# Layer-1 weights in 2 KB rows, q's transpose ahead of y's, and a reordered opening, in a two-layer hybrid encoder on eight cores

**Trace summary.** How to read it: one execution, slowest core, us unless ns; L and a number is a source line. 1 busy time by engine, 2 the same in 40 slices (tenths; PEclk the granted TensorE clock), 3 DMA queues, 4 the chain that set the end, 5 groups by cost and what they waited for, 6 DMA issues and landing times.

```text
span 687.6 us, 13724 instructions; the slowest of 8 cores (657.3 to 687.6 us)
## 1 busy us (share of the span) xinstructions
PE 576.4 (84%) x4343; PEld 319.2 (46%) x4343; DVE 372.8 (54%) x799; ACT 344.0 (50%) x698; POOL 123.8 (18%) x162
## 2 busy tenths in 40 slices
PE   0235889999999999997059599979999999999996
PEld 0233455445564555563034255535554545555553
DVE  1315435666665665665026555637665656665756
ACT  2123665354746464646026437445757464656550
POOL 6023111012021212121012022302020202030210
PEclk9997999999999999999569889999999999999999
DMA  8999996099939995959977939791836263562513
GB/s 150 204 200 199 172 168 129 13 188 176 222 56 174 194 188 115 147 109 152 65 97 176 189 67 205 153 195 40 177 55 188 66 154 88 128 119 67 101 40 108
DMA packets 115350, 93.35 MB, mean 136 GB/s; under 512 B 100176, under 2 KB 100560, under 8 KB 113360
## 3 DMA queue, kind: packets, MB, share of 16 engines
q1 hardware_dynamic: 108656, 60.49, 43.8%
q0 software_dynamic: 6624, 31.98, 28.1%
HBM read 79.35 MB, written 17.83 MB: 141 GB/s over the span
## 4 chain that ended last, share of the span: by engine, by line
PE 61%; DMA 17%; SPq 6%; DVE 5%; issue 5%; ACT 5%; POOL 1%; DVEq 0%; ACTq 0%; POOLq 0%
PE ps L449 32%; PE ps L549 13%; DMA sb_yT<-sb_y 8%; DMA sb_spare<-ada 5%; PE ps L518 4%; DMA sb_Qz<-sb_qx 4%; SPq L1603 3%; PE ps L420 3%; PE ps L537 3%; PE ps L437 1%; DVE sb_y L1160 1%; SPq L1582 1%; DVE sb_ssq L1096 1%; ACT sb_qsq L832 1%; SPq L1591 1%
## 5 line engine op out<-in xcount | busy, mean ns | idle before, releaser
L449 PE MATMUL ps<-sb_WA,sb_hT 128*128 128x512 bf16 x1232 | 290.8, 381 | 3.3 <-ACT sb_sg L791 1.2
L449 PEld LDWEIGHTS ps<-sb_WA,sb_hT 128*128 128x128 bf16 x1232 | 117.8, 98 | 126.3 <-issue 10.2
L549 PE MATMUL ps<-sb_Wout,sb_yT 128*128 128x512 bf16 x544 | 130.6, 384 | 36.6 <-DMA sb_yT<-sb_y 34.5
L850 ACT ACTIVATE sb_PT<-ps 128x512 bf16<-128x512 f32 x204 | 117.7, 594 | 57.2 <-PE ps L518 55.2
L1475 POOL TENSOR_TENSOR sb_wgt<-sb_sg,sb_rinv 128x512 f32<-128x512 bf16 x34 | 35.8, 1054 | 439.3 <-DVE sb_rinv L1150 439.3
L549 PEld LDWEIGHTS ps<-sb_Wout,sb_yT 128*128 128x128 bf16 x544 | 52.0, 98 | 92.7 <-issue 40.8
L1172 DVE TENSOR_TENSOR ps<-ps,sb_gate_bc 128x512 f32<-128x512 f32 x68 | 47.3, 695 | 83.3 <-PE ps L549 83.3
L518 PE MATMUL ps<-sb_Qz,sb_Kz 128*128 128x256 bf16 x408 | 75.8, 275 | 15.9 <-ACT sb_PT L850 8.9
L1460 POOL COPY sb_Kz<-sb_Kn 64x1536 bf16<-64x1536 bf16 (+1 forms) x40 | 55.9, 1396 | 35.2 <-DVE sb_Kn L1050 30.8
L518 PEld LDWEIGHTS ps<-sb_Qz,sb_Kz 128*128 128x128 bf16 x408 | 34.4, 98 | 42.6 <-issue 18.5
L1175 DVE TENSOR_TENSOR sb_xres<-ps,sb_xres 128x512 f32<-128x512 f32 x68 | 47.1, 692 | 7.1
(11 more groups left out here) (117 smaller groups left out, 594.1 us busy)
## 6 DMA issues: line engine op xcount, KB each, us to landing
x<-sb_xres SPq DMA_DIRECT2D x18, 512.0 KB, 4.6
sb_xres<-x SPq DMA_DIRECT2D x17, 512.0 KB, 4.5
out<-sb_xres SPq DMA_DIRECT2D x16, 512.0 KB, 3.1
sb_WB<-ada POOLq DMA_DIRECT2D x12, 512.0 KB, 11.4
sb_xres<-xin SPq DMA_DIRECT2D x12, 512.0 KB, 6.7
sb_Wout<-w_out POOLq DMA_DIRECT2D x4, 1024.0 KB, 35.4
sb_xres<-xin POOLq DMA_DIRECT2D x6, 512.0 KB, 54.9
sb_Wout<-ada POOLq DMA_DIRECT2D x4, 512.0 KB, 26.1
```

The costliest lines, as they stand in the source:

```text
L449: m = nc.tensor.matmul(o[:], lhsT=H[:, kc, i * 128:(i + 1) * 128], rhs=W[:, kc, :], start=(kc == 0), stop=(kc == 7))
L549: m = nc.tensor.matmul(o[:], lhsT=yT[i][:, c, :], rhs=Wout[:, hf, c, :], start=(c == 4), stop=(c == 3))
L850: nc.scalar.activation(out=PT[kv * 3 + r][:], in_=ps[3 + t % 2][:], func=AF.Exp).then_inc(s_pt, 1)
```

**Timings so far.**

| | value |
|---|---|
| median of 3 runs | 695.09 us (694.26 to 704.37) |
| the profiled execution: its time, and the span of its slowest core | 688.63 us, 687.6 us (core 2) |
| spans of cores 0 to 7 | 664.9, 659.6, 687.6, 657.3, 663.8, 659.1, 661.6, 676.0 us |
| TensorE, VectorE, ScalarE, GpSimd busy on core 2 | 84%, 54%, 50%, 18% |
| TensorE busy on core 3, 60 to 140 us (the opening after the first loads) | 71.3 of 80 us |
| TensorE busy on core 3, 470 to 560 us (layer 1 at full pace) | 88.9 of 90 us |
| a transpose of y by DMA, median from issue to landing | 3.1 us (62 of them) |
| software queue | 6624 packets, 31.98 MB written |
| its loads, counted from the page | 46, so 144 packets each: 128 rows and 16 |

**Computes.**

```python
def reference(x, c, ...):                       # x (2, 8192, 1024) float32
    cond = jax.nn.silu(c)
    for l in range(2):
        shift, scale, gate = split(cond @ w_ada[l] + b_ada[l], 3)
        h = _rms(x) * norm_gain[l]
        h = h * (1.0 + scale[:, None, :]) + shift[:, None, :]
        q, k, v, g_attn, u, v_gm, g_gm = split(h @ w_in[l])     # 1024 -> 2816
        # 8 query heads and 2 key/value heads of 64, band of +-128 tokens, ALiBi, sink, q and k normed
        attn = _windowed_gqa(q, k, v, q_gain[l], k_gain[l], sink[l])
        gm = _chunked_gmlp(u, v_gm, w_s[l], b_s[l])             # chunks of 128 tokens
        y = concatenate([attn * silu(g_attn), gm * silu(g_gm)])
        x = x + gate[:, None, :] * (y @ w_out[l])
    return x
```

**Change tried.** Layer 1's input and output weights lie in memory as 8 x 128 x n instead of 128 x 8 x n, and the load walks them as partition, k, n: eight rows of 4 x n bytes for each partition (2 KB for n = 512, 1 KB for kv) where there was one. Layer 0's weights stay as they were. Each load has a semaphore of its own. SyncE issues the transpose of q's next block ahead of the two of y in every step. The opening has another assignment of PSUM banks for q, k, v and the turned q (two of them go to banks 5 and 6), and another order on ScalarE and VectorE; the load of the gate's bias in the opening waits for one more event, the first attention gate.

```diff
-    w_in = {k: dram("w_" + k, [DEPTH, 128, 8, n], F32, IN) for k, (c, n) in SECS.items()}
+    w_in = {(0, k): dram("w0_" + k, [128, 8, n], F32, IN) for k, (c, n) in SECS.items()}
+    w_in.update({(1, k): dram("w1_" + k, [8, 128, n], F32, IN).rearrange("k p n -> p k n") for k, (c, n) in SECS.items()})
...
-    w_out = dram("w_out", [DEPTH, 2, 128, 8, 512], F32, IN)
+    w_out = [dram("w_out0", [2, 128, 8, 512], F32, IN)]
+    w_out.append(dram("w_out1", [2, 8, 128, 512], F32, IN).rearrange("h k p n -> h p k n"))
...
         def load_sec(l, k):
-            nc.gpsimd.dma_start(out=woff[l, k], in_=w_in[k][l]).then_inc(d_w[k], 16)
+            nc.gpsimd.dma_start(out=woff[l, k], in_=w_in[l, k]).then_inc(d_w[l, k], 16)
...
# TensorE, the opening
             turn(n2, 0, bC)
-            turn(n2, 1, bB)
+            turn(n2, 1, bD)
             qp(p0, 0, 5)
             qp(p0, 1, 6)
             k_proj(n2, bA)
-            v_proj(n2, bD)
+            v_proj(n2, bB)
             k_norm(n2, bA)
-            q_turn(p0, 0, bC)
-            qp(p1, 0, bB)
-            q_turn(p0, 1, bD)
-            qp(p1, 1, bC)
+            qp(p1, 0, bC)
+            q_turn(p0, 0, bD)
+            qp(p1, 1, bB)
+            q_turn(p0, 1, 5)
...
# VectorE, the opening
             v_place(n0, bC)
+            v_place(n1, bD)
+            normed(n2)
             k_place(n0, bB)
-            v_place(n1, bD)
             k_place(n1, bA)
-            normed(n2)
...
# SyncE, the opening
+            sy.wait_ge(s_rb, 1)
+            sy.wait_ge(s_sg, 1)
+            load_gate_bias(0)
             q_turn(p2, 0)
...
-        sy.wait_ge(s_rb, 1)
-        load_gate_bias(0)
         opening()
# SyncE, every step
             store(prev, 0)
+            q_turn(b, 0)
             y_turn(a, 0, 0)
             y_turn(a, 0, 1)
-            q_turn(b, 0)
             store(prev, 1)
```

More of the change, by code:

```diff
@@ L205, in build_program @@
     d_ada1 = [sem(f"d_ada1_{k}") for k in range(4)]
-    d_w = {k: sem("d_w" + k) for k in SECS}
-    d_wo = [sem(f"d_wo{h}") for h in range(2)]
+    d_w = {(l, k): sem(f"d_w{l}{k}") for l in range(DEPTH) for k in SECS}
+    d_wo = [[sem(f"d_wo{l}_{h}") for h in range(2)] for l in range(DEPTH)]
     s_eps, s_rbh, s_rbl, s_rb = sem("s_eps"), sem("s_rbh"), sem("s_rbl"), sem("s_rb")
@@ L416, in k_proj @@
                 W = woff[n.blocks[i0][0], "kv"]
-                pe.wait_ge(d_w["kv"], 16 * (n.blocks[i0][0] + 1))
+                pe.wait_ge(d_w[n.blocks[i0][0], "kv"], 16)
                 for kc in range(8):
@@ L444, in project @@
             W = woff[p.l, sec]
-            pe.wait_ge(d_w[sec], 16 * (p.l + 1))
+            pe.wait_ge(d_w[p.l, sec], 16)
             o = bank(bk)
@@ L546, in out @@
             for c in (4, 5, 6, 7, 0, 1, 2, 3):
-                pe.wait_ge(d_wo[hf], 16 * (p.l + 1))
+                pe.wait_ge(d_wo[p.l][hf], 16)
                 pe.wait_ge(*y_there(p, i, c // 4))
@@ L622, in opening @@
             ga(p0, 0, bA)
-            q_turn(p1, 0, bB)
+            q_turn(p1, 0, bD)
             score(p0, 0, 0, 2)
-            q_turn(p1, 1, bC)
+            q_turn(p1, 1, 6)
             score(p0, 0, 1, 0)
-            ga(p0, 1, bD)
+            ga(p0, 1, bC)
             score(p0, 0, 1, 1)
@@ L631, in opening @@
             weigh(p0, 0, 0)
-            ga(p1, 1, bC)
+            ga(p1, 1, bD)
             score(p0, 1, 0, 0)
@@ L902, in opening @@
             k_square(n0, bB)
+            square(n2)
+            scale(n2)
             k_square(n1, bA)
@@ L905, in opening @@
             k_scale(n1, bA)
-            square(n2)
-            scale(n2)
             q_square(p0, 0, 5)
@@ L913, in opening @@
             k_scale(n2, bA)
-            q_square(p1, 0, bB)
+            q_square(p1, 0, bC)
             prob(p0, 0, 0, 0)
             q_scale(p1, 0)
-            q_square(p1, 1, bC)
+            q_square(p1, 1, bB)
             q_scale(p1, 1)
@@ L926, in opening @@
             gate_attn(p0, 0, bA)
-            gate_attn(p0, 1, bD)
+            gate_attn(p0, 1, bC)
             gate_attn(p1, 0, bB)
-            gate_attn(p1, 1, bC)
+            gate_attn(p1, 1, bD)
             gate_gmlp(p0, 0, bA)
@@ L1283, in opening @@
             v_place(n0, bC)
+            v_place(n1, bD)
+            normed(n2)
             k_place(n0, bB)
-            v_place(n1, bD)
             k_place(n1, bA)
-            normed(n2)
             modulate(n2, 0, bC)
-            modulate(n2, 1, bB)
+            modulate(n2, 1, bD)
             q_reduce(p0, 0)
@@ L1292, in opening @@
             q_norm(p0, 0, 5)
+            v_place(n2, bB)
             q_norm(p0, 1, 6)
-            q_copy(p0, 0, bC)
-            v_place(n2, bD)
+            q_copy(p0, 0, bD)
             k_place(n2, bA)
-            q_copy(p0, 1, bD)
             q_reduce(p1, 0)
-            q_norm(p1, 0, bB)
+            q_copy(p0, 1, 5)
+            q_norm(p1, 0, bC)
             q_reduce(p1, 1)
-            q_norm(p1, 1, bC)
-            q_copy(p1, 0, bB)
-            q_copy(p1, 1, bC)
+            q_norm(p1, 1, bB)
+            q_copy(p1, 0, bD)
+            q_copy(p1, 1, 6)
             normed(n3)
@@ L1429, in load_wout @@
                 po.wait_ge(s_out, 35 + h)
-            nc.gpsimd.dma_start(out=Wout[:, h], in_=w_out[l, h]).then_inc(d_wo[h], 16)
+            nc.gpsimd.dma_start(out=Wout[:, h], in_=w_out[l][h]).then_inc(d_wo[l][h], 16)
         def load_x(n):
@@ L1721, in make_in_maps @@
         "hot": hot,
-        "w_out": np.ascontiguousarray(_rows(w_out).reshape(DEPTH, 128, 8, 2, 512).transpose(0, 3, 1, 2, 4)),
+        "w_out0": np.ascontiguousarray(_rows(w_out[0]).reshape(128, 8, 2, 512).transpose(2, 0, 1, 3)),
+        "w_out1": np.ascontiguousarray(w_out[1].reshape(8, 128, 2, 512).transpose(2, 0, 1, 3)),
         "mats": np.ascontiguousarray(np.stack([ident.astype(ml_dtypes.bfloat16), bd], axis=1)),
@@ L1726, in make_in_maps @@
     for k in SECS:
-        shared["w_" + k] = _rows(w_in[:, :, cols[k]])
+        shared["w0_" + k] = _rows(w_in[0][:, cols[k]])
+        shared["w1_" + k] = np.ascontiguousarray(w_in[1][:, cols[k]].reshape(8, 128, -1))
     nblk_seq = SEQ // 128
```

**Outcome.** New time over old: 0.9254, so faster.

| | before | after |
|---|---|---|
| median of 4 runs | 696.84 us (694.26 to 704.37) | 644.20 us (642.61 to 648.35) |
| ratio | | 0.9254, 95% interval 0.9168 to 0.934 |
| profiled execution | 688.63 us | 648.35 us |
| spans of cores 0 to 7 | 657.3 to 687.6 us | 646.1, 629.2, 632.8, 641.6, 633.1, 647.3, 636.0, 643.6 us |
| software queue | 6624 packets, 31.98 MB | 13792 packets, 31.98 MB |

What follows compares the result with a forecast made beforehand. TensorE was taken as busy nearly all the time except where the layers meet. Core 2: 687.6 - 32 (rows) - 2 (q) - 1 (opening) = 653 us; with the timed median 6.5 us above the profiled run, 660 us, range 643 to 689.

Steps and rivals of the forecast that it cites:

- the slowest core loses its time in two transposes of y: Where the layers meet, the slowest core's chain holds y transposes of 35.6 and 20.2 us; the median transpose of y takes 3.1 us.
- they fall to 8 to 10 us each: The two long y waits on core 2, together 55.9 us, were to fall to 18 us, a drop of 38 us.
- layer 1's loads land after a median of 36.8 us: Layer 1's loads, queued from 316 and 374.7 us just before the long waits begin, were said to land after a median 36.8 us.
- each engine alternates transpose packets with load rows: On each DMA engine small transpose packets take turns with 16 KB load rows; 2 KB rows make each turn an eighth as long.
- the loads give back 6 us: Layer 1's loads land later relative to TensorE, which arrives sooner, taking back some 6 of the 38 us.
- the load that was named: In step 9 TensorE would wait for gg and ga, loads landing about 15 us later: the slow case, about 710 us.
- the opening touches 9 us of idle time and is worth 1 us: The opening's new order touches 9 us of idle TensorE time, priced at 1 us since loads bound much of it.
- q ahead of y is worth 1 to 3 us: Issuing q's transpose ahead of y's takes 1 to 3 us off the waits for q, counted as 2; y loses nothing.
- the two small terms: The opening's order, counted at 1 us, and q's transpose ahead of y, counted at 2 us.

**Why the prediction was right, and where it was off.**

The main cause of the gain is the length of the load rows in layer 1. With the rows of 16 KB put back alone the changed kernel took 678.2 us instead of 644.2; the kernel before with short rows alone took 668.3 us against the 686.2 us that it took beside that run. The rest is the new opening, about 11 us (668.3 us with the short rows alone, 657.1 with the opening and a semaphore for each load too), and q's place, 12.9 us (657.1 to 644.2). One after the other: 18.0 + 11.1 + 12.9 = 42.0 us. Against the runs made together with the changed kernel, in which the kernel before took 696.8 us, the gain is 52.6 us.

The parts don't simply add up. With the new opening in all four kernels:

| | rows of 16 KB | rows of 2 KB |
|---|---|---|
| q's transpose behind the two of y | 678.5 us (two executions) | 657.1 us |
| q's transpose ahead of them | 678.2 us | 644.2 us |

- *Step: the slowest core loses its time in two transposes of y, 35.6 and 20.2 us, beside layer 1's loads, and short rows cut them.* Right in place and direction. Between the issue of layer 1's kv load and of its last output-weight load the worst core took 125.2 us before and 95.5 us after.
- *Step: they fall to 8 to 10 us each, which takes 38 us off.* The new length was too low: in the changed kernel they took 11 to 15 us, and with short rows alone up to 17.9 us. And the sum took the length of a transpose, from issue to landing, for time lost. TensorE works through part of it: for all of y it idled 34.5 us on the slowest core before and 2.5 us on the slowest core after. The sum counted 55.9 us where 34.5 were idle, and 18 us where 2.5 were left. The two errors largely cancel, and that 38 us lies near the 32.0 us that went is in part luck.
- *Step: layer 1's loads land after a median of 36.8 us.* This figure counts layer 0's loads in the opening too. On that core layer 1's kv and q landed after 30.6 and 34.7 us, and gg, ga, vg and u after 8.7, 12.5, 16.6 and 9.5 us.
- *Step: each engine alternates transpose packets with load rows, so a turn is an eighth as long.* The direction held, the picture did not. With 16 KB rows an ordinary core's transpose landed at 365.9 us, just behind the last load at 364.7 us: it waited for the whole queue. And two rows of 8 KB made the wait longer, 25 to 31 us on every core, not something between. The Trainium skill, page DMA: Bandwidth & Descriptors, section Queues, rings and completion order, states that a DMA engine switches between queues only at the end of a packet of several descriptors, some 9 to 17. By that rule a turn of the load queue is many rows long, and the starved transpose with 16 KB rows and the 12 us with 2 KB rows agree with it. An estimate from that page's figure: the profile's packets come to 9 for each of 16 engines in a load of 16 KB rows, 17 in one of 8 KB rows and 65 in one of 2 KB rows, so the first two could pass in a single turn and the last takes four or more. That 8 KB rows made the wait longer than 16 KB rows does not follow from it.
- *Step: the loads give back 6 us, because they land later relative to TensorE.* Right in kind and size: layer 1's vg took 27.2 us to land on the slowest core, where it had taken 16.1 us on an ordinary one before, and TensorE waits 4.9 us there (at most 5.0 us on the eight cores), for u, which was not the load that was named (gg and ga).
- *Step: the opening touches 9 us of idle time and is worth 1 us.* It was worth 11.1 us, so this term of the sum failed. TensorE idled 7.29 us for the scaling of the third unit of tokens on VectorE. That scaling stood behind k's placement on VectorE, and the squares that it needs stood behind k's scaling on ScalarE, which came last; with both moved ahead TensorE idled 0.58 us, and kv's load in step 7 was issued at 305.4 us instead of 315.5 us. No run took the two moves apart. The forecast took the loads to bound the opening; they did up to about 40 us, not after.
- *Step: q ahead of y is worth 1 to 3 us.* It was worth 12.9 us with short rows, so this term failed by as much as the opening's. It was about right for rows of 16 KB (678.5 against 678.2 us): there q's first piece grew from 7 or 8 us to some 20 us on seven of the eight cores (on core 0 TensorE idled 15.5 us in it and not 4.5) and ate up what the later ones gave. The forecast priced the move by itself and not together with the short rows. It also counted only the one wait of 7 us. On the slowest core before, five more followed it, of 3.0 to 4.3 us (at 513, 546, 578, 610 and 642 us). They cost less than their length: TensorE idled 6.9 us for q in all, 4.6 of them at the first. With short rows, moving q ahead took the median core from 249.1 to 241.1 us behind the issue of the last output-weight load, and the highest core from 99.4 to 95.5 us between the issue of kv's load and that one. Why q's place also shortens the second of these is not shown.
- *The number.* 660 us was forecast, range 643 to 689; 644.2 us came, 1.2 us above the low end. The sum was 35 us, and 52.6 us came (42.0 us against the later runs of the kernel before). The rows were forecast at 32 us and are worth 18.0 alone, 21.4 with the opening, 34.0 when taken away last; the two small terms, 3 us in all, were 24 us.

What stays open: what holds the transposes up. With 16 KB rows SyncE spent 15.6 us of an ordinary core's 19.8 us inside the instruction that issues the transpose (2.4 us of 12.9 on the slowest core of the changed kernel), and with two rows of 8 KB at most 7.9 us of 25 to 31, so the long waits are not all of one kind, and no run took issue and transfer apart. Open too is why some cores with 16 KB rows move only 75 GB/s (218 on an ordinary core) for some 20 us while their DMA share is above 1, and whether the long wait with 8 KB rows is a mild form of it: the one core looked at moved 133 GB/s over its wait, against 111 GB/s over the whole wait of a core that had 16 KB rows and loads some 20 us late. No run tried a row between 2 and 8 KB.

**What to carry to other kernels.**

When small DMA transposes on the critical path share the engines with bulk loads from another queue, the length of the load's contiguous rows is a lever of its own: here rows of 2 KB instead of 16 KB took 18 to 34 us off at the same bytes, depending on what else had changed, and cost GpSimd 0.94 us instead of 0.60 us to issue a load. Half-way is no safe choice; measure each length. With a slowest-of-eight metric, read the worst core's stall and not the ordinary one's. Price a wait by the idle time of TensorE in it and not by its length in the chain (a y transpose of 12.9 us cost 2.5 us), and price a reordering in the kernel in which it will stand: q's place was worth 0.3 us beside long rows and 12.9 us beside short ones.

**What the runs showed of the hardware.**

- Queued beside transposes, loads in 16 KB rows had two outcomes on cores that ran the same program: landing 5 us apart with the transposes starved behind them (218 GB/s), or everything some 20 us late (75 GB/s at DMA share 1.08 in the last 20 us).
- Beside loads in 16 KB rows the instruction by which SyncE issues a transpose of y took 15.5 to 19.0 us on all eight cores (with rows of 16 KB put back in the changed kernel); the one before it in the same step took 1.2 to 1.5 us.
- 2 KB rows 512 bytes apart and 256 KB apart took the same time, 643.95 and 644.20 us.
- VectorE's two scalings of 128x1024 took 2.56 us where they ran beside GpSimd's copies of k and the casts behind them, and 1.41 us while GpSimd was idle; the casts took 1.13 us instead of 0.32 us. GpSimd in the timeline of core 2 before, and of core 5 after:

```profile
54.40 3.05 POOL L1460 COPY sb_Kz<-sb_Kn 64x1536 bf16<-64x1536 bf16 x2 [0.35 <-DVE sb_Kn L1050]
57.58 1.13 POOL L1448 CAST sb_Vaug<-sb_cols 128x2 bf16<-128x2 f32 x2
```

```profile
55.91 0.32 POOL L1450 CAST sb_Vaug<-sb_cols 128x2 bf16<-128x2 f32 x2
```

The Trainium skill, page SBUF — State Buffer, section Who interferes with whom, states that VectorE in a two-port mode and GpSimd exclude each other for a whole instruction, and that a scaling of this kind can enter such a mode. The traces agree: 1.15 us of the opening's gain on VectorE (2.56 less 1.41) goes with it.
